# Four moves of work between ScalarE and VectorE in a two-layer decoder step

### What is the reference?

```python
def project_inputs(xn, pos, w_in, q_g, k_g, kidx_g, gla_wa2, gla_ba):
    h = xn @ w_in
    q, k, v, qi, ki, wi, gq, gk, gv, ga, gr, gate_a, gate_b = jnp.split(h, offs, axis=-1)
    q = partial_rope(rms_norm(q.reshape(B, T, N_HEADS, HEAD_DIM), q_g), pos, ROT_DIM)
    k = partial_rope(rms_norm(k.reshape(B, T, N_KV_HEADS, HEAD_DIM), k_g), pos, ROT_DIM)
    ki = partial_rope(rms_norm(ki, kidx_g)[:, :, None, :], pos, IDX_ROT_DIM)[:, :, 0, :]
    ...
# dsa_attention
    score = jnp.einsum('bqh,bqhs->bqs', wiblk, jax.nn.relu(s))
    _, idx = lax.top_k(score, topk)            # softmax over these keys alone
# gla_recurrence, by chunks
    o = o + jnp.einsum('bhts,bhse->bhte', attn, vc)
    S = jnp.exp(b_last)[..., None] * S + jnp.einsum('bhsd,bhse->bhde', kc * jnp.exp(b_last - b), vc)
# merge_and_ffn
    merged = sigmoid(gate_a) * (attn_o @ w_oa) + sigmoid(gate_b) * (g_out @ w_ob)
    x = x + merged @ w_o
    x = x + (silu(gt) * up) @ w_down
```

### What does the change do?

ScalarE copies all four prompt tiles of the GLA values (VectorE keeps tiles 0 and 1 of the other row kinds). Six of 18 top-k rounds that stood in the `rgv` panels stand in the GLA tiles. The root of a norm step is formed at the next step, ahead of that step's square, and the norm step of the fifth key tile stands behind the last `rqi` panel. The sigmoids of the first gate pair stand behind the copies of the last attention tiles and no longer at the start of the first `oab` panel. In layer 0 the high copy of panel 1 stands between the input copies of k tiles 4 and 5.

```diff
-TOPK_AT = ((1, 1, 1, 2), (1, 1, 1, 2), (1, 1, 1, 2), (1, 1, 1, 2))
+TOPK_AT = ((2, 1, 1, 2), (2, 1, 1, 2), (2, 2, 1, 2), (2, 2, 1, 2))
+DVE_ROWS = {"rq": (0, 1), "rkv": (0, 1), "rqi": (0, 1), "rgv": ()}
...
             for kt in range(KD):
+                if kt == 5:
+                    self.weights(1)
                 self.split_in(1, kt)
...
                 else:
-                    due = NTILE
+                    due = NTILE + 1
...
-        items = [[], [("gaT",)] + normed[0], normed[1] + [("z",)], ...
+        items = [normed.pop(0), [("gaT",)] + normed[0], normed[1] + [("z",)], ...
...
-                 [("index", 2, 1)], topk(3), [("index", 3, 0)], [("index", 3, 1)], topk(2), [("kidx_turn", 0)], topk(2),
-                 [("kidx", 0), ("kidx_turn", 1)], topk(4), [("kidx", 1)], topk(4), [("sindex",)], topk(3)]
+                 [("index", 2, 1)], topk(3), [("index", 3, 0)], [("index", 3, 1)], topk(2), [("kidx_turn", 0)], topk(1),
+                 [("kidx", 0), ("kidx_turn", 1)], topk(2), [("kidx", 1)], topk(3), [("sindex",)], topk(1)]
...
             self.mix_high(kt)
             self.add("mix_low", kt)
+        self.add("first_gates")
...
+                def norm_root(u):
...
+                    e.wait_ge(rows_ss, u_all + 1)
+                    e.activation(root, root, ACT.Ln, bias=eps_t[0:n, :], scale=1.0 / HD).then_inc(rows_ln, 1)
+                    e.wait_ge(rows_ln, u_all + 1)
+                    e.activation(root, root, ACT.Exp, scale=-0.5).then_inc(rows_std, 1)
...
-                        if kind_p == "oab":
...
+                        if kind_p == "oab" and idx:
+                            gate_pair(idx)
+                    elif kind == "first_gates":
+                        gate_pair(0)
...
-                            for t in (2, 3):
+                            for t in range(len(DVE_ROWS[kind_p]), 4):
...
+                        if u:
+                            norm_root(u - 1)
                         e.activation(sq_rows[0:n, 0:heads, :], rows, ACT.Square).then_inc(rows_sq, 1)
-                        e.wait_ge(rows_ss, u_all + 1)
-                        root = sums[0:n, u % 2, 0:heads]
-                        e.activation(root, root, ACT.Ln, bias=eps_t[0:n, :], scale=1.0 / HD).then_inc(rows_ln, 1)
-                        e.wait_ge(rows_ln, u_all + 1)
-                        e.activation(root, root, ACT.Exp, scale=-0.5).then_inc(rows_std, 1)
+                    elif kind == "qn_end":
+                        norm_root(len(plan.norm_order) - 1)
...
-                            for t in (0, 1):
+                            for t in DVE_ROWS[kind_p]:
```

More of the change, by code:

```diff
@@ L504, in build_layer @@
             self.finish(p)
-        assert len(normed) == NTILE
-        items = [[], [("gaT",)] + normed[0], normed[1] + [("z",)], [("z_min",)] + normed[2], [("decay",)],
+        assert len(normed) == NTILE + 1
+        items = [normed.pop(0), [("gaT",)] + normed[0], normed[1] + [("z",)], [("z_min",)] + normed[2], [("decay",)],
                  [("decay_ref",)] + normed[3],
@@ L2038, in copy_w, with gate_pair @@
                     e.activation(w_hi[:, p % 2, 0:n], w_raw[:, p % RAW_RING, 0:n], ACT.Copy).then_inc(w_hi_done, 1)
+                def norm_root(u):
+                    part, t = plan.norm_order[u]
+                    n, heads = tile_rows(t), norm_rows(part, t)[2]
+                    u_all = nth(u, len(plan.norm_order))
+                    root = sums[0:n, u % 2, 0:heads]
+                    e.wait_ge(rows_ss, u_all + 1)
+                    e.activation(root, root, ACT.Ln, bias=eps_t[0:n, :], scale=1.0 / HD).then_inc(rows_ln, 1)
+                    e.wait_ge(rows_ln, u_all + 1)
+                    e.activation(root, root, ACT.Exp, scale=-0.5).then_inc(rows_std, 1)
+                def gate_pair(idx):
+                    for gate, gates in ((gate_b, "gtb"), (gate_a, "gta")):
+                        e.wait_ge(free(group_of(gates, idx)), emptied(group_of(gates, idx)))
+                        e.activation(gate[:, idx, :], gate[:, idx, :], ACT.Sigmoid).then_inc(gates_done, 1)
                 def exp_head(n):
@@ L2069, in body @@
                         kind_p, idx, _ = PANELS[step[1]]
-                        if kind_p == "oab":
-                            for gate, gates in ((gate_b, "gtb"), (gate_a, "gta")):
-                                e.wait_ge(free(group_of(gates, idx)), emptied(group_of(gates, idx)))
-                                e.activation(gate[:, idx, :], gate[:, idx, :], ACT.Sigmoid).then_inc(gates_done, 1)
+                        if kind_p == "oab" and idx:
+                            gate_pair(idx)
+                    elif kind == "first_gates":
+                        gate_pair(0)
                     elif kind == "xstat":
```

### What does the profiler show before the change?

How to read it: one execution, slowest core, us unless ns; L and a number is a source line. 1 busy time by engine, 2 the same in 40 slices (tenths; PEclk the granted TensorE clock), 3 DMA queues, 4 the chain that set the end, 5 groups by cost and what they waited for, 6 DMA issues and landing times.

```text
span 1787.5 us, 33218 instructions
## 1 busy us (share of the span) xinstructions
PE 1731.1 (97%) x12738; PEld 1627.0 (91%) x12738; DVE 1085.6 (61%) x2089; ACT 798.4 (45%) x1544; POOL 783.9 (44%) x510
## 2 busy tenths in 40 slices
PE   8998999999999999999999989999999999999998
PEld 6885998889999999999988869978899999999998
DVE  2758675464688438528537677835647872583472
ACT  5443224564466336426434422336645652463352
POOL 2324351523446446446333324525234563564452
PEclk9999999999999999999999999999999999999999
DMA  4222234214323323413122223341323233234122
GB/s 160 77 78 72 69 82 127 69 37 131 95 67 95 112 60 95 121 39 89 56 80 77 64 73 81 84 136 48 93 85 95 72 95 107 60 95 116 51 57 80
DMA packets 263302, 151.05 MB, mean 85 GB/s; under 512 B 15910, under 2 KB 255594, under 8 KB 263146
## 3 DMA queue, kind: packets, MB, share of 16 engines
q1 hardware_dynamic: 262968, 148.86, 30.0%
q10 hardware_dynamic: 178, 0.07, 0.0%
HBM read 141.53 MB, written 7.37 MB: 83 GB/s over the span
## 4 chain that ended last, share of the span: by engine, by line
PE 81%; DVE 13%; ACT 3%; issue 2%; DMA 0%; POOL 0%; ACTq 0%; DVEq 0%
PE prod L1484 39%; PE prod L1540 8%; PE prod L1541 8%; PE prod L1542 8%; PE prod L1428 2%; PE prod L1429 2%; PE prod L1430 2%; PE aux L1899 1%; DVE scores L2843 1%; PE aux L1887 1%; DVE top L2841 1%; DVE scores L2826 1%; PE aux L1862 1%; DVE aux L2658 1%; ACT w_hi L2038 1%
## 5 line engine op out<-in xcount | busy, mean ns | idle before, releaser
L1923 POOL TENSOR_TENSOR w_lo<-w_raw,w_hi 128x1024 fp32r<-128x1024 f32 (+2 forms) x160 | 369.0, 2306 | 718.7 <-ACT w_hi L2038 706.1
L2038 ACT ACTIVATE w_hi<-w_raw 128x1024 fp32r<-128x1024 f32 (+2 forms) x159 | 162.2, 1020 | 278.9 <-PE prod L1484 247.7
L1484 PE MATMUL prod<-in_hi,w_hi 128*128 128x288 f32 x1024 | 235.6, 312 | 18.9 <-DVE gv_rows L2481 11.3
L1484 PE MATMUL prod<-in_hi,w_lo 128*128 128x288 f32 x1024 | 221.3, 298 | 0.0
L1484 PE MATMUL prod<-in_lo,w_hi 128*128 128x288 f32 x1024 | 220.7, 297 | 0.0
L1540 PE MATMUL prod<-t_hi,ff_hi 128*128 128x288 f32 x704 | 208.6, 296 | 1.1 <-ACT in_sum L2092 0.6
L1484 PE MATMUL prod<-mid_hi,w_hi 128*128 128x288 f32 x960 | 207.7, 298 | 2.0 <-DVE mid_lo L2417 2.0
L1541 PE MATMUL prod<-t_lo,ff_hi 128*128 128x288 f32 x704 | 207.9, 295 | 0.0
L1542 PE MATMUL prod<-t_hi,ff_lo 128*128 128x288 f32 x704 | 207.1, 294 | 0.0
L1484 PE MATMUL prod<-mid_lo,w_hi 128*128 128x288 f32 x960 | 206.3, 296 | 0.0
L1484 PE MATMUL prod<-mid_hi,w_lo 128*128 128x288 f32 x960 | 206.3, 296 | 0.0
(11 more groups left out here) (333 smaller groups left out, 3760.8 us busy)
## 6 DMA issues: line engine op xcount, KB each, us to landing
w_raw<-in_w_in SPq DMA_DIRECT2D x72, 512.0 KB, 4.0
ff_gate<-in_w_ffn_gu SPq DMA_DIRECT2D x44, 512.0 KB, 5.1
ff_up<-in_w_ffn_gu SPq DMA_DIRECT2D x44, 512.0 KB, 3.9
w_raw<-in_w_ffn_down SPq DMA_DIRECT2D x32, 512.0 KB, 3.8
w_raw<-in_w_o SPq DMA_DIRECT2D x16, 512.0 KB, 3.8
w_raw<-in_w_ffn_down SPq DMA_DIRECT2D x16, 384.0 KB, 3.3
k_pages<-in_cache_k SPq DMA_DIRECT2D x32, 128.0 KB, 2.1
v_pages<-in_cache_v SPq DMA_DIRECT2D x32, 128.0 KB, 2.1
```

The lines of the kernel that those rows point to most:

```text
L1484: ins = e.matmul(slot(g)[:, h, :], w[:, slot_w, i * P:(i + 1) * P], a[:, i, h * HALF:(h + 1) * HALF], start=first, stop=last)
L1923: e.tensor_tensor(w_lo[:, p % 2, 0:n], w_raw[:, p % RAW_RING, 0:n], w_hi[:, p % 2, 0:n].bitcast(F32), ALU.subtract).then_inc(w_lo_done, 1)
L2038: e.activation(w_hi[:, p % 2, 0:n], w_raw[:, p % RAW_RING, 0:n], ACT.Copy).then_inc(w_hi_done, 1)
```

### How fast was the old version?

| what | before |
|---|---|
| median of 3 runs | 1788.8 us (1788.6 to 1789.45) |
| the profiled execution | 1789.28 us, span 1787.5 us |
| TensorE busy | 1731.1 us, 97% of the span |
| VectorE busy | 1085.6 us, 61% |
| ScalarE busy | 798.4 us, 45% |
| POOL busy | 783.9 us, 44% |
| one top-k round on 256 columns, start to start | 0.98 us (MAX8 at 159.67 and at 160.66 us) |
| TensorE idle between the last `rgv` matmul and the first `gr` matmul, layer 0 | 5.66 us, granted clock 0.70 in that stretch |

### What was expected?

TensorE, busy for 97% of the span, was taken to set the time. Waits of 22.1 us plus some 6 us of clock made a 28 us ceiling; 1788.8 - 28 + 4 of new waits = 1764.8 us, range 1758 to 1775.

### Did it help?

Faster: a run takes 0.82% less time than it did.

| what | before | after |
|---|---|---|
| median | 1788.7 us (6 runs) | 1774.42 us (6 runs, 1770.4 to 1775.16) |
| ratio to before, 95% interval | | 0.9918 [0.9908, 0.9928] |
| span of the profiled execution | 1787.5 us | 1773.4 us |
| TensorE busy | 1731.1 us | 1726.9 us |

A forecast was written before the change was run, and what follows sets the result against it.

The forecast's parts named there:

- four waits: TensorE's waits for GLA value copies, last norm rows, low weights and last attention tiles, 22.1 us, each to shrink to a few tenths.
- the main cause: TensorE's 11.3 us wait for VectorE's GLA value copies ends, with copies on ScalarE and six top-k rounds moved away.
- the wait for the last attention tiles: TensorE's 3.1 us behind a table load, to shrink to a few tenths with sigmoids placed behind the last tiles.
- the low-weight waits of the row panels: TensorE's 3.2 us for POOL's low weights behind ScalarE, to shrink to a few tenths with roots one step behind.
- The fourth wait: TensorE's 4.5 us for the last norm rows, to shrink to a few tenths with the fifth key tile normed later.
- ScalarE's freedom from VectorE's sums: With roots one step behind, ScalarE no longer sits on VectorE's sums ahead of a weight copy; no cost was counted.
- The clock: Slow matmuls behind each of the two longer waits in each layer cost 1.5 us, some 6 us in all.
- The price of the six rounds: Six rounds, some 6 us a layer, enter the GLA tiles; 2 us a layer of new waits allowed.
- The way to the other side: VectorE limits from index scores to last mask; six rounds (12 us) land on the path, 1792 us; slower: chance 0.02.

### Why was the prediction right in its direction and too high in its gain?

The forecast was 1765 us, with a range from 1758 to 1775 us; measured were 1774.4 us. The direction and the main cause were right, the gain was 14.3 us and not 24 us. That the time lies inside the range, by 0.6 us, owes to the width of the range: one of four waits stayed, and a new one came that the forecast had not named.

**The main cause.** TensorE waited 5.7 us in each layer, at the end of the GLA value panels, for two copies that stood in VectorE's queue behind top-k rounds. In the trace of before the last round ends, the two copies run, and TensorE's next matmul ends an idle time of 5.66 us:

```profile
176.51 0.47 DVE L2843 MATCH_REPLACE8 scores_s<-top8s,scores_s 64x326 f32<-64x326 f32 x1
177.02 1.41 DVE L2481 TENSOR_SCALAR gv_rows<-prod,r_rows 128x512 f32<-128x512 f32 x2
...
178.57 0.82 PE L1484 MATMUL prod<-in_hi,w_hi 128*128 128x288 f32 x2 [5.66 <-DVE gv_rows L2481]
```

The forecast that this wait ends was right: 11.3 us over both layers went to nothing. With only the value copies and the rounds moved, the kernel took 1777.0 us, against 1789.2 us of the kernel before beside it: 12.2 us less, nearly all of the gain. The forecast took copies and rounds together; that was one more than was needed. ScalarE's copies alone took 1777.6 us, the six rounds alone 1776.7 us. Two ways round one obstacle do not add.

**The step that failed: "I expect all four waits to shrink to a few tenths".** Beside the wait for the value copies two more did: the wait for the last attention tiles (3.1 us) and the low-weight waits of the row panels (3.2 us) went. That the moved sigmoids and the later roots ended these two is read from the trace of the whole change; neither move was tried on the kernel before by itself. What the earlier high copy of the second panel in layer 0 does by itself is not shown either. The fourth wait, for the last norm rows ahead of the first column panel, went from 4.5 to 3.9 us only. The forecast held that VectorE would be free for its copies once the fifth key tile's norm step stood behind them. But VectorE was still at the fourth tile's step: one of its products, 0.42 us long elsewhere, took 2.51 us, and it ends 0.3 us after a pass in which POOL forms low weights.

**The term that was missing: a new wait of 5.2 us.** The forecast counted ScalarE's freedom from VectorE's sums as pure gain. It is not: a root formed one step later lets ScalarE give out the next high weights earlier, and with them POOL starts its pass earlier (at 104.24 us and not 108.83 us, and at 115.61 us and not 118.21 us, in layer 0), over the very products with which VectorE norms the indexer rows. Two of them in each layer took 2.0 to 2.3 us and not 0.21 us, VectorE took the next turned key tile out of PSUM late, and TensorE waited 2.6 us a layer in a place where it had not waited before. With the indexer roots alone put back at their own step the kernel took 1767.4 us, without that wait. With three POOL passes a layer cut from 1024 to 16 columns, which leaves old values in the rest of these low weights, and nothing else moved, both this wait and the norm-row wait were gone and the kernel took 1764.1 us. This is where the expected gain went.

The trace of before had the warning. A product of VectorE in the norm steps takes 0.42 us, and its like, right ahead of the late norm-row copies, takes 2.01 us beside a POOL pass that ends at 89.80 us:

```profile
84.68 0.42 DVE L2428 TENSOR_TENSOR kv_rows<-kv_rows,sums 128x256 f32<-128x256 f32 x1
...
88.06 2.01 DVE L2428 TENSOR_TENSOR kv_rows<-kv_rows,sums 128x256 f32<-128x256 f32 x1
```

```profile
87.40 2.40 POOL L1923 TENSOR_TENSOR w_lo<-w_raw,w_hi 128x1024 fp32r<-128x1024 f32 x1 [3.63 <-ACT w_hi L2038]
```

By these two lengths POOL's pass cost VectorE 1.6 us there, an estimate, against a norm-row wait of 2.3 us in that layer. So the forecast had looked for the cause of this wait in the order of VectorE's steps, and by this estimate much of it lay with POOL already; no run takes POOL's pass out of the kernel before.

The Trainium skill, SBUF — State Buffer, section "Who interferes with whom", says that a VectorE instruction with two inputs in SBUF contends with a GpSimd (POOL) instruction that reads SBUF. The same page of the Trainium skill, section "Summary: rules for kernel authors", says that the second one to issue is blocked until the first finishes. By that rule the products wait for the end of POOL's pass, and the trace after agrees: POOL's pass runs from 115.61 to 117.98 us, and the product that starts at 115.82 us ends at 115.82 + 2.26 = 118.08 us.

**The clock: right in kind, wrong as a fixed price.** The forecast put 1.5 us of slow matmuls behind each of the two longer waits, 6 us in all. TensorE's busy time fell by 4.2 us, and not all of that hangs on these waits: in two stretches of the attention, 285 to 295 us and 1165 to 1175 us, the granted clock was 0.83 before, and from 285 to 295 us it is 1.00 after, while from 340 to 350 us it was 1.00 before and is 0.83 after. Behind the value wait the gain came (the 24 matmuls there took 5.01 us before and take 3.19 us after; the granted clock from 172 to 180 us is 1.00 after, 0.70 before); behind the norm-row wait the 18 matmuls took 4.17 us in layer 0 and 2.62 us in layer 1 of the same execution, after waits of 1.9 and 2.0 us; and the k_t wait brought slow matmuls of its own (3.98 us and 4.11 us against 2.60 us).

**The price of the six rounds: right, a little high.** Allowed were 2 us a layer for new waits in the GLA tiles, measured is 1.0 us: with the extra round VectorE is later with the gated tile, ScalarE waits 2.62 us for it, and the key rows behind that come 1.0 us late for TensorE. The forecast took 16.06 of 20 us for the fullest stretch of VectorE in these tiles; from 240 to 260 us it is busy for 16.36 us, which changes nothing in the sum.

**The way to the other side**, 1792 us, was VectorE as the real limit up to the last mask, with the six moved rounds on the path; its figure was given without a sum. It did not come about: the wait for the last masks is 1.9 us before and after.

### What carries over to other kernels?

A change that lets an engine run earlier also starts what hangs on it earlier. Before its shorter wait is booked as gain, look for where the next engine's pass then falls: here ScalarE's freedom moved POOL's 2.4 us passes onto VectorE's shortest and most urgent products, at a cost of 6 to 7 us. In a timeline, an instruction that takes ten times its usual length and ends with another engine's pass is worth more than any busy share. And where two edits remove the same wait, try one first: here one alone gave 11.6 us, the other alone 12.6 us, both together 12.2 us.

### What did the runs show of the hardware?

VectorE's products of two SBUF operands were held to the end of POOL's pass (0.21 us became 2.03 and 2.26 us, 0.42 us became 2.51 us), but not every step of VectorE was: a MAX8 of one SBUF operand in the trace after at 176.82 us, inside a POOL pass from 176.62 to 179.15 us, took 0.41 us, as long as ever, and a difference with one operand in PSUM (d_t) took 0.69 us in the trace of before at 110.04 us, inside a POOL pass from 108.83 us that took 2.37 us, as in the trace after at 108.16 us, where POOL is idle. Nor were products of two tiles the only steps held: a scaling of the sample rows by one factor a row (64x320) took 1.98 us in the trace of before at 93.11 us, inside a POOL pass from 92.53 to 94.90 us, and 0.38 us in the trace after at 90.57 us, where POOL is idle.

The granted clock does not follow the length of the last wait alone. After waits of 2.0 us in both layers the kernel with the indexer roots put back ran its next 18 matmuls in 2.62 us; the kernel with the short POOL passes, which waited nowhere in that stretch, ran 18 matmuls in 4.12 us (the granted clock from 96 to 100 us is 0.60, most of it at the lower of the two levels, 1.2 and 2.4 GHz) right behind ten small matmuls that contract over 17 rows and took 2.5 us. The same small matmuls run in the whole change too, where the 18 behind them took 2.59 us. What decides between the two was not settled here.
